# Compressing both units of a pair of sequences in one stream of 256 columns

**Profiler page.** How to read it: one execution, slowest core, us unless ns; L and a number is a source line. 1 busy time by engine, 2 the same in 40 slices (tenths; PEclk the granted TensorE clock), 3 DMA queues, 4 the chain that set the end, 5 groups by cost and what they waited for, 6 DMA issues and landing times.

```text
span 934.7 us, 17098 instructions
## 1 busy us (share of the span) xinstructions
PE 917.6 (98%) x6252; PEld 747.1 (80%) x6252; DVE 481.5 (52%) x1376; ACT 304.1 (33%) x659; POOL 129.7 (14%) x258
## 2 busy tenths in 40 slices
PE   9999999999999999899999999999999999999998
PEld 7888778877777777788898887888777877778887
DVE  4124578876744675034240335888676536751331
ACT  3135533246733113300121363422577321233000
POOL 0420000002033361000060000000100413600000
PEclk9999999999999999999999999999999999999999
DMA  8554556317199798244463445562262997973332
GB/s 304 193 165 150 182 211 251 134 57 271 46 316 384 266 386 305 101 135 148 165 199 141 147 147 170 232 259 91 102 226 67 369 366 276 383 243 138 135 136 91
DMA packets 56789, 188.98 MB, mean 202 GB/s; under 512 B 9218, under 2 KB 22914, under 8 KB 44418
## 3 DMA queue, kind: packets, MB, share of 16 engines
q1 hardware_dynamic: 43426, 138.56, 41.9%
q0 software_dynamic: 12992, 49.16, 14.1%
q10 hardware_dynamic: 288, 0.18, 0.1%
HBM read 177.47 MB, written 18.77 MB: 210 GB/s over the span
## 4 chain that ended last, share of the span: by engine, by line
PE 83%; DVE 7%; ACT 4%; DVEq 3%; issue 2%; DMA 1%; ACTq 0%; SPq 0%
PE ps L875 21%; PE ps L1038 18%; PE ps L1360 9%; PE ps L1254 5%; PE ps L1372 3%; PE ps L1366 3%; PE ps L887 3%; PE ps L1159 2%; PE ps L1334 2%; PE ps L1148 1%; DVE arena L1906 1%; PE ps L1233 1%; PE ps L1126 1%; PE ps L864 1%; PE ps L900 1%
## 5 line engine op out<-in xcount | busy, mean ns | idle before, releaser
L875 PE MATMUL ps<-hT,slab 128*128 128x264 f32 (+1 forms) x1184 | 271.4, 388 | 0.0
L875 PEld LDWEIGHTS ps<-hT,slab 128*128 128x128 f32 (+1 forms) x1184 | 223.1, 190 | 38.7 <-issue 1.1
L1038 PE MATMUL ps<-hT,slab 128*128 128x264 f32 x736 | 174.2, 394 | 1.3 <-ACT arena L1384 1.3
L1038 PEld LDWEIGHTS ps<-hT,slab 128*128 128x128 f32 x736 | 138.7, 192 | 31.0 <-DVEq L2060 3.2
L1384 ACT ACTIVATE arena<-ps 128x512 f32<-128x512 f32 (+21 forms) x152 | 69.6, 484 | 181.9 <-PE ps L875 62.6
L1360 PE MATMUL ps<-Y,slab 128*128 128x264 f32 x384 | 85.8, 387 | 0.0
L1360 PEld LDWEIGHTS ps<-Y,slab 128*128 128x128 f32 x384 | 73.0, 191 | 12.2
L1781 DVE SCALAR_TENSOR_TENSOR arena<-arena,small 128x264 f32<-128x264 f32 x26 | 11.0, 489 | 108.2 <-ACT arena L1459 108.2
L1254 PEld LDWEIGHTS ps<-arena,w 128*128 128x128 f32 x512 | 58.4, 192 | 10.0 <-issue 6.6
L1254 PE MATMUL ps<-arena,w 128*128 128x128 f32 x512 | 61.4, 279 | 0.0
L595 POOL DMA_DIRECT2D arena<-in_pages_kv_dram x64 | 33.3, 520 | 154.4 <-DVEq L2290 117.6
(11 more groups left out here) (365 smaller groups left out, 1211.8 us busy)
## 6 DMA issues: line engine op xcount, KB each, us to landing
slab<-in_weights_dram SPq DMA_DIRECT2D x84, 1024.0 KB, 5.0
arena<-in_pages_kv_dram SPq DMA_DIRECT2D x64, 256.0 KB, 8.2
arena<-in_pages_kv_dram POOLq DMA_DIRECT2D x64, 256.0 KB, 6.8
arena<-in_pages_kv_dram POOLq DMA_DIRECT2D x64, 128.0 KB, 8.3
arena<-in_pages_kv_dram SPq DMA_DIRECT2D x64, 128.0 KB, 11.5
out_dram<-in_state_win_dram POOLq DMA_DIRECT2D x2, 4088.0 KB, 24.6
arena<-in_state_hgrn_dram SPq DMA_DIRECT2D x2, 2048.0 KB, 10.9
out_dram<-arena POOLq DMA_DIRECT2D x2, 2048.0 KB, 9.1
```

The costliest lines, as they stand in the source:

```text
L875: last = mm(ps[0:job[3], n % 2, 0:LT], v[:, k, job[2]:job[2] + job[3]], hT[:, k, :], start=(k == 0), stop=(k == KD - 1))
L1038: last = mm(ps[:, bank, 0:LT], v[:, k, (d % 2) * 128:(d % 2) * 128 + 128], hT[:, k, :], start=(k == 0), stop=(k == KD - 1))
```

**Old kernel.**

| what | value |
|---|---|
| time, median of 3 | 937.5 us |
| the profiled execution: its time, its span | 936.39 us, 934.7 us |
| TensorE matmul busy | 917.6 us (98%) x6252 |
| TensorE weight load busy | 747.1 us (80%) |
| VectorE, ScalarE busy | 481.5 us (52%), 304.1 us (33%) |
| share of the chain that ended last | PE 83%, DVE 7%, ACT 4% |
| compression matmuls (line 1254) | x512, busy 61.4 us, mean 279 ns of one |
| HBM over the span | 210 GB/s |

**Reference program.**

```python
def _compress(kv, pe, w1, b1, w2):
    B, lk, h, d = kv.shape
    n_cmp = (lk - CMP_BLOCK) // CMP_STRIDE + 1
    idx = jnp.arange(n_cmp)[:, None] * CMP_STRIDE + jnp.arange(CMP_BLOCK)[None, :]
    blk = kv[:, idx] + pe[:, None, :]
    blk = jnp.swapaxes(blk, 2, 3).reshape(B, n_cmp, h, CMP_BLOCK * d)
    return jax.nn.silu(blk @ w1 + b1) @ w2
```

**Patch.** Scores keep their order by unit. The compression is done once a pair, after the scores of its second unit, by 16 matmuls that read the two units' buffers in one stream of 256 columns. A view KB2 spans two neighbouring buffers. The semaphore counts pairs instead of units, and each load that waited for a unit waits for the pair: the keys of units 4 and 5 for pair 0, those of 6 and 7 for pair 1, and the values for pairs 2 and 3.

```diff
         KB = [at(o, 2, 4, NKEY) for o in (8192, 16384, 12288, 20480)]
+        KB2 = [arena[:, o:o + 16384].rearrange("p (f r) -> p f r", f=2)[:, :, 0:8 * NKEY].rearrange("p f (b c) -> p f b c", c=NKEY) for o in (8192, 12288)]
...
-        pg_p = Steps("pg_p", [f"u {u}" for u in range(NUNIT)])
+        pg_p = Steps("pg_p", [f"p {p}" for p in range(NPAIR)])
...
         def load_keys(engine, l, u, odd, pages, sequences=(0, 1)):
 
             if u >= 4:
-                engine.wait_ge(pg_p.sem, pg_p(l, f"u {u - 4}"))
+                engine.wait_ge(pg_p.sem, pg_p(l, f"p {u // 2 - 2}"))
...
         def window_keys(engine, l, p):
 
             if p >= 2:
-                engine.wait_ge(pg_p.sem, pg_p(l, f"u {2 * p - 3}"))
+                engine.wait_ge(pg_p.sem, pg_p(l, f"p {p - 2}"))
...
-                sp.wait_ge(pg_p.sem, pg_p(l, "u 4"))
+                sp.wait_ge(pg_p.sem, pg_p(l, "p 2"))
                 for s in (4, 5):
                     load_values(sp, l, s, 0, pages)
-                sp.wait_ge(pg_p.sem, pg_p(l, "u 6"))
+                sp.wait_ge(pg_p.sem, pg_p(l, "p 3"))
                 for s in (6, 7):
                     load_values(sp, l, s, 0, pages)
-                sp.wait_ge(pg_p.sem, pg_p(l, "u 7"))
+                sp.wait_ge(pg_p.sem, pg_p(l, "p 3"))
                 load_values(sp, l, 3, 0, pages)
...
-                def compress(u):
-
-                    p, hf = u // 2, u % 2
-                    if hf == 0 and p >= 2:
+                def compress(p):
+
+                    if p >= 2:
                         pe.wait_ge(dc_a.sem, dc_a(l, f"c {p - 2}"))
-                    blocks = KB[u % 4].rearrange("p e i c -> p (e i) c")
                     out = ps[:, 6 + p % 2, :].rearrange("p (e v x) -> p v e x", e=2, v=2)
                     for kv in range(2):
                         for t in range(ST):
                             o = K_CMP + (kv * ST + t) * 2 * NPB8
-                            last = mm(out[:, kv, :, 64 * hf:64 * hf + 64], w1[:, kv, t, :], blocks[:, :, o:o + 2 * NPB8],
+                            last = mm(out[:, kv].rearrange("p e (f x) -> p f e x", f=2), w1[:, kv, t, :], KB2[p % 2][:, :, :, o:o + 2 * NPB8],
                                       start=(t == 0), stop=(t == ST - 1))
-                    last.then_inc(pg_p.sem, pg_p.mark(f"u {u}"))
+                    last.then_inc(pg_p.sem, pg_p.mark(f"p {p}"))
...
                     page_scores(u)
                     if u % 2:
                         window_scores(u // 2)
-                    compress(u)
+                    if u % 2:
+                        compress(u // 2)
                     if u >= 2 and u % 2 == 0:
                         compressed(u // 2 - 1)
...
                 def shift(p):
 
-                    act.wait_ge(pg_p.sem, pg_p(l, f"u {2 * p + 1}"))
+                    act.wait_ge(pg_p.sem, pg_p(l, f"p {p}"))
```

More of the change, by code:

```diff
@@ L806, in _ @@
                     load_keys(pool, l, u, 1, pages)
-                pool.wait_ge(pg_p.sem, pg_p(l, "u 4"))
+                pool.wait_ge(pg_p.sem, pg_p(l, "p 2"))
                 for s in (4, 5):
                     load_values(pool, l, s, 1, pages)
-                pool.wait_ge(pg_p.sem, pg_p(l, "u 5"))
+                pool.wait_ge(pg_p.sem, pg_p(l, "p 2"))
                 for s in range(NS):
                     window_values(pool, l, s)
-                pool.wait_ge(pg_p.sem, pg_p(l, "u 6"))
+                pool.wait_ge(pg_p.sem, pg_p(l, "p 3"))
                 for s in (6, 7):
                     load_values(pool, l, s, 1, pages)
-                pool.wait_ge(pg_p.sem, pg_p(l, "u 7"))
+                pool.wait_ge(pg_p.sem, pg_p(l, "p 3"))
                 load_values(pool, l, 3, 1, pages)
@@ L1659, in _ @@
                     take_compressed(p)
-                act.wait_ge(pg_p.sem, pg_p(l, f"u {NUNIT - 1}"))
+                act.wait_ge(pg_p.sem, pg_p(l, f"p {NPAIR - 1}"))
                 copy(SS[:, 0:PAST].rearrange("p (b c) -> p b c", b=2), ps[:, 0:2, :], SCALE)
```

**Outcome.** Change in run time: +0.94%.

The change makes the kernel slower: 946.7 us against 937.5 us (medians of twelve runs each; 942.97 to 949.66 and 936.05 to 942.54), a ratio of 1.0094 with an interval of 1.0079 to 1.0109. The profiled execution took 946.56 us, with a span of 944.9 us against 934.7.

What follows compares the result with a forecast made beforehand. TensorE was taken to set the time: 9.8 us of added waits less 3.5 saved gave +6.3 us, about +5.5 after up to 0.8 taken back. Predicted 943.0 us, range 939.5 to 946.5; chance of slower 0.85.

Steps and rivals of the forecast that it cites:

- 9.8 us of waits in all: Before the w2 products of the page stage, TensorE waits uncovered for copies, adds and Silu: 4.9 us a layer, 9.8 in all.
- The 1.5 us for the second pair: In each layer's page stage, the second pair's uncovered wait for Silu was put at 1.5 us, beside 1.9 and 1.5.
- The saving of the wide stream: In compression, one stream takes 7.10 us a pair instead of 7.54, saving 0.44 a pair, about 3.5 over eight pairs.
- The later release of the key buffers: Key buffers come free about 5 us later; little waiting expected in the page stage, up to 2 us a layer possible.
- VectorE's chain: In layer 2 the last w2 product already waited 0.79 us for this chain, which takes up to 0.8 us back.

**Why the prediction was right, and where it was wrong.**

**The main cause was named and sized.** TensorE must wait for a chain of two copies, two adds and Silu before each w2 product, and the change took away the compression of 3.8 us that had stood between. The forecast was 9.8 us of waits in all; the trace of the changed kernel shows 9.7 us in six waits. The 1.5 us for the second pair was put in without a row, and 1.46 was measured. Taking this cover away alone, with narrow streams and with buffers released unit by unit, gave 949.3 us against 937.9 in its own comparison (ratio 1.0107), and the same 9.7 us of waits. The change as a whole had a ratio of 1.0094. So the lost cover is the main cause of the 9 us.

**The clock was left out of the sum.** This is the term that was missing, and the kernel took 946.7 us and not the 943.0 forecast, at the upper end of the range (946.5; 937.5 us times the ratio is 946.3). The first wait of a layer is 1.92 us, and behind it the granted clock fell to 1.2 GHz for about 3 us, at a cost of 1.6 us in each layer. Filling the waits with matmuls that nobody reads kept the clock up and gave 943.85 us, although the w2 products came no sooner. The twelve runs of the changed kernel sort by their mean clock, which counts falls anywhere in the kernel: 943.0 to 943.4 us at 0.996, 948.3 to 949.7 at 0.991. The page "TensorE: Matmul & The Clock Gate" of the Trainium skill (section "What's actually happening") says that the default state of the clock is throttled and that activity releases it; the traces here agree, at 1.2 GHz behind waits of 1.92 us. In one run, whose late key loads brought half of the rows, the clock stayed up behind the same wait of 1.92 us, and the time was 942.6 us. So the prediction's sum fits the case in which the clock holds in the page stages. In part that is luck: it gave the shorter compression 0.7 us too much, and of the waits that go away it missed one of 0.5 us for window keys. It forgot that waits of this length put the clock at risk.

**The saving of the wide stream was right in kind, too large in size.** It was put at 3.5 us from the rate of streams of 264 columns, taking 3.77 us for each narrow block. By the starts of the blocks the compression got shorter by 2.8 us, as a narrow block that was followed by a w2 product had taken only 3.67 us, and a pair in one stream takes 7.11. Not all of this is the stream's. With narrow streams kept in the new order a pair's two blocks took 7.34 us together, so the wide stream is worth about 1.9 us, and 0.9 come from doing the two blocks without a break. That kernel took 948.05 us, a ratio of 1.0125 against the change's 1.0094; the intervals overlap.

**The later release of the key buffers was judged harmless for the wrong reason.** The prediction counted a load of 11 to 12 us against a pair of 12 us and expected little waiting, at most 2 us a layer. In the changed kernel there was none. But the release in pairs alone, put into the kernel before, took 943.65 us, 6.7 us more than its own comparison's 936.9, with 7.6 us of waits for keys and window keys. What had been overlooked is that the queues then stand all but idle for some 7 us, instead of 2.5, ahead of a stretch in which they are full. The rates were read too well also: 4 MB take 11 to 14 us at the 305 to 386 GB/s that were named, and in the profile page of the kernel before, the slices in which the two stages begin show 266 and 276 GB/s. In the change the waits for Silu come first, and the keys land in their shadow. Moving the w2 product behind the pair's compression uncovered them: 958.7 us, slower than the change. Only with hardly any late keys loaded besides did the time come back, to 938.85 us, about that of the kernel before.

**What was said of VectorE's chain came true.** VectorE is in its long search when the sums of the last pair arrive. The wait of 0.79 us for it in the second layer, which the prediction gave back, is gone in the changed kernel.

**What stays open.** Why the clock falls behind a wait of 1.92 us in one run and not in another, no run here tells. The length of the wait alone doesn't decide it: the kernel before stood still for 2.48 us at 383 us and kept its clock, the changed kernel for 2.29 us at 388 us and lost it, and both lost it ahead of the second layer's page stage (at 760 and 765 us) behind a wait of 0.64 us. Behind the waits of 1.46 us for Silu it held in every trace. The first wait is longer than these by ScalarE's table load for Silu (1.28 us, done 0.4 us after the adds); loading the table earlier was not tried. Nor was a mending tried that keeps both the cover and the early release.

**What to carry to other kernels.**

When two pieces of work are merged, ask what each had covered: here 2.8 us of streaming were bought with 9.7 us of waiting for a chain of 2.4 to 2.9 us on other engines, which a profile without waits had kept invisible. Two delays over the same stretch hide each other, so take each away and put each in alone before one of them is called harmless: lost cover and late buffers cost 9.7 and 7.6 us of waits alone, and together only the longer of the two. Add to a new wait of TensorE the risk of the slower clock behind it, here 1.6 us behind each wait of 1.92 us.

**What the runs showed of the hardware.**

- A stop of TensorE of 1.92 us was enough for a granted clock of 1.2 GHz over some 3 us, in the profiled runs of the change, of the narrow streams in the new order and of the cover taken away alone, and not in that of the change with half key rows. Stops of 1.46 us in the same kernels left it at 1.00.
- Loads that wrote 64 of 128 partitions, half of the bytes, kept the queues busy nearly as long as whole ones: 198 to 217 GB/s at a DMA share of 0.94 to 1.05, where whole pages ran at 388 GB/s at 1.03. With the w2 product later in both, a load landed in 7.0 us (SyncE) and 6.8 us (GpSimd) instead of 9.6 and 7.3. The page "SBUF — State Buffer" of the Trainium skill (section "Door 1: The DMA port swizzle") says that partitions 0 to 63, those loaded here, reach only 8 of the 16 ports; the halved rate agrees. To take load off the queues, leave out transfers or most of their rows, not half of the partitions.
- In float32, 32 matmul records of 256 columns took 7.10 us from their start to the next group's, 222 ns each, and 64 of 128 columns 7.34 us, 115 ns each. So two narrow records take 7 to 8 ns more than a wide one, and this was all that the wide stream could save. Single groups of 32 narrow records took 3.77 us ahead of scores, 118 ns each; that number holds the change to the next group too.
